# Four modulation chunks moved from the first input projection into the first attention

## The edit

The first projection takes six modulation chunks instead of ten. The seventh and the eighth are summed at the head of the first attention, between the latent norm and the first combine; the ninth and the tenth at its end, around the store of the first half of the last head group. The loads are asked for in the matching places of GpSimd's program.

```diff
-ADA_IN_GEMM = 10
-ADA_MIX = ADA_EARLY + ADA_IN_GEMM
+ADA_IN_GEMM = 6
+ADA_ATTN = ADA_EARLY + ADA_IN_GEMM
+ADA_MIX = ADA_ATTN + 4
...
-            for a in range(ADA_EARLY, ADA_MIX):
+            for a in range(ADA_EARLY, ADA_ATTN):
                 load_ada(a + ADA_RING)
             pool.wait_ge(lam_exp_in, 1)
             pool.memset(KI4, 0.0).then_inc(ki_cleared, 1)
             root(0, 4)
+            for a in range(ADA_ATTN, ADA_ATTN + 2):
+                load_ada(a + ADA_RING)
             for b in range(NB):
                 root(4, 8)
-            for a in range(ADA_MIX, ADA_FFN):
+            for a in range(ADA_ATTN + 2, ADA_FFN):
                 load_ada(a + ADA_RING)
...
-                    if g == 0 and p % 2 == 1:
+                    if g == 0 and p % 2 == 1 and ADA_EARLY + (p - SPLITS) // 2 < ADA_ATTN:
                         ada_step(ADA_EARLY + (p - SPLITS) // 2)
...
                 norm_latent(layer)
                 if layer == 0:
+                    ada_step(ADA_ATTN)
+                    ada_step(ADA_ATTN + 1)
+                if layer == 0:
                     lambdas()
                 combine(layer, 0)
...
+                if layer == 0:
+                    ada_step(ADA_ATTN + 2)
                 weights((0,))
                 xt_split_lo(t, 0)
                 store(layer, "C00")
+                if layer == 0:
+                    ada_step(ADA_ATTN + 3)
                 xt_split_lo(t, 1)
```

## The program it belongs to

```python
mod = jax.nn.silu(c) @ ada_w[l] + ada_b[l]
sh_m, sc_m, g_m, sh_f, sc_f, g_f = jnp.split(mod, 6, axis=-1)
hn = adaln(x, mix_norm_g[l], sh_m, sc_m)
(a_q, ..., d_v) = jnp.split(hn @ w_in[l], IN_SPLITS, axis=-1)
o_a = diff_attention(...)
o_b = latent_attention(...)
o_c = indexed_sparse_attention(...)
o_d = chunk_band_attention(...)
y = jnp.concatenate([o_a, o_b, o_c, o_d], axis=-1) @ w_out[l]
x = x + g_m[:, None, :] * y
hn = adaln(x, ffn_norm_g[l], sh_f, sc_f)
```

## Where the time went without the edit

| | |
|---|---|
| time before | 2189.4 us, median of 3 (2186.38 to 2190.78) |
| profiled execution | 2186.83 us, its span 2185.1 us |
| busy share of the span | TensorE 95%, VectorE 76%, ScalarE 61%, GpSimd 2% |
| granted TensorE clock, mean | 0.961 of full speed |
| DMA | 573.68 MB, 263 GB/s in the mean |

### Its profile

How to read it: one execution, slowest core, us unless ns; L and a number is a source line. 1 busy time by engine, 2 the same in 40 slices (tenths; PEclk the granted TensorE clock), 3 DMA queues, 4 the chain that set the end, 5 groups by cost and what they waited for, 6 DMA issues and landing times.

```text
span 2185.1 us, 26636 instructions
## 1 busy us (share of the span) xinstructions
PE 2074.9 (95%) x9734; PEld 1714.3 (78%) x9734; DVE 1665.5 (76%) x2029; ACT 1340.4 (61%) x1846; POOL 51.7 (2%) x84
## 2 busy tenths in 40 slices
PE   8978999997999999999999999999979999888998
PEld 7757788885778888888888888888858887777887
DVE  5776777776678989999898989989986555355554
ACT  4353444445358878788888878888854445464443
POOL 0000000000000000000000000000000000000000
PEclk8987999998699999999999999999989999989999
DMA  9913588580269999999999989999955554304551
GB/s 390 388 44 130 202 312 321 214 327 25 78 264 350 373 338 374 361 350 364 349 366 344 375 329 371 361 359 362 374 222 204 184 191 154 135 20 162 188 190 58
DMA packets 80615, 573.68 MB, mean 263 GB/s; under 512 B 9088, under 2 KB 9728, under 8 KB 12272
## 3 DMA queue, kind: packets, MB, share of 16 engines
q1 hardware_dynamic: 71264, 516.98, 62.2%
q0 software_dynamic: 6784, 48.66, 5.9%
q10 hardware_dynamic: 2448, 6.41, 0.8%
HBM read 570.97 MB, written 1.05 MB: 262 GB/s over the span
## 4 chain that ended last, share of the span: by engine, by line
PE 87%; DVE 7%; ACT 3%; DMA 2%; issue 1%; POOL 0%; ACTq 0%; DVEq 0%; POOLq 0%
PE ps L584 25%; PE ps L586 25%; PE ps L585 25%; DMA Z<-in_ada 1%; PE ps L535 1%; PE ps L826 1%; PE ps L855 1%; PE ps L1021 1%; PE ps L994 1%; ACT arena L1373 1%; PE ps L840 1%; PE ps L686 1%; DVE xt_words L1995 1%; PE ps L755 1%; DVE weights_low L1800 1%
## 5 line engine op out<-in xcount | busy, mean ns | idle before, releaser
L2256 DVE TENSOR_TENSOR weights_low<-ring,weights_high 128x1024 fp32r<-128x1024 f32 x668 | 797.3, 1223 | 48.6 <-ACT weights_high L1477 35.8
L1477 ACT ACTIVATE weights_high<-ring 128x1024 fp32r<-128x1024 f32 x668 | 706.4, 1060 | 93.6 <-PE ps L586 80.8
L584 PE MATMUL ps<-weights_high,xt_high 128*128 128x512 f32 x1832 | 736.0, 402 | 11.3 <-DVE weights_low L1800 3.2
L586 PE MATMUL ps<-weights_high,xt_low 128*128 128x512 f32 x1832 | 720.9, 393 | 0.0
L585 PE MATMUL ps<-weights_low,xt_high 128*128 128x512 f32 x1832 | 720.1, 393 | 0.0
L1171 ACT ACTIVATE weights_high<-ring 128x1024 fp32r<-128x1024 f32 x298 | 313.6, 1058 | 299.0 <-PE ps L586 293.2
L1800 DVE TENSOR_TENSOR weights_low<-ring,weights_high 128x1024 fp32r<-128x1024 f32 x298 | 362.2, 1223 | 175.8 <-ACT weights_high L1171 175.2
L584 PEld LDWEIGHTS ps<-weights_high,xt_high 128*128 128x128 f32 x1832 | 347.9, 190 | 82.4 <-DVE weights_low L1800 4.9
L586 PEld LDWEIGHTS ps<-weights_high,xt_low 128*128 128x128 f32 x1832 | 347.4, 190 | 74.0
L585 PEld LDWEIGHTS ps<-weights_low,xt_high 128*128 128x128 f32 x1832 | 348.0, 190 | 68.8 <-issue 0.8
L584 PE MATMUL ps<-weights_high,hT_high 128*128 128x512 f32 x688 | 268.5, 390 | 1.2 <-DVE hT_low L2266 1.2
(11 more groups left out here) (247 smaller groups left out, 1438.6 us busy)
## 6 DMA issues: line engine op xcount, KB each, us to landing
ring<-in_stream SPq DMA_DIRECT2D x483, 1024.0 KB, 4.9
Z<-in_ada POOLq DMA_DIRECT2D x40, 1024.0 KB, 6.3
Z<-in_ada SPq DMA_DIRECT2D x4, 1024.0 KB, 11.5
ring<-in_ada SPq DMA_DIRECT2D x2, 1024.0 KB, 18.5
arena<-in_ada SPq DMA_DIRECT2D x2, 1024.0 KB, 25.5
Z<-in_na POOLq DMA_DIRECT2D x1, 2048.0 KB, 7.6
Z<-in_dil POOLq DMA_DIRECT2D x1, 2048.0 KB, 11.9
band<-in_band ACTq DMA_DIRECT2D x2, 768.0 KB, 16.1
```

Source lines behind the costliest of these rows:

```text
L584: nc.tensor.matmul(out, xh, wh, start=n, stop=False, skip_group_check=True)
L586: return nc.tensor.matmul(out, xl, wh, start=False, stop=last, skip_group_check=True)
L1477: act.activation(WH[:, slot, :], raw, ACT.Copy).then_inc(m["hi_ready"], 1)
L2256: nc.vector.tensor_tensor(WL[:, slot, :], raw, WH[:, slot, :].bitcast(F32), ALU.subtract).then_inc(m["lo_ready"], 1)
```

## Expected

The prediction took TensorE to bound the projection from about 85 us and VectorE to be nearly full in the attention. About 3 us at the head plus 0.3 us at the end gave +3.3 us, or 2192.7 us, between 2187 and 2198 us.

## Measured

Change in run time: +0.21%.

The changed kernel took 2191.97 us (median) against 2186.32 us of the kernel before beside it: the ratio is 1.0021, with a 95% interval from 1.0011 to 1.0031.

The account below looks back on a forecast made before the run.

Parts of the forecast that it names:

- Nothing off for the projection: First projection: the four steps leaving it, 2 x 1.28 us of VectorE each, were hidden under TensorE, so no gain.
- The end is covered: Attention's end: the two steps there fall into waits, such as one of 3.44 us; 0.3 us added.
- Part of the idle time behind the combine isn't free: Attention's head: of VectorE's 3.53 us idle, TensorE's turn (0.61 us) and ScalarE's Relu (0.61 us) must follow the later combine.
- the time of the index sum: Attention's head: the first index sum would start near 129.7 us instead of 126.78 us, about 3 us later.
- The mis-sized term: Attention behind the first index sum: the delay of about 3 us is carried down a VectorE chain with few gaps.
- The faster way: Projection ends and output projection's chunks arrive earlier, the attention hides all its steps: about 2184 us; chance of faster 0.13.

## Review

### Why the prediction was right

The cause of the 0.21% is the place of two modulation steps: they stand ahead of the first combine, for which TensorE and ScalarE wait. With the change, the stretch of the attention from the latent norm's root to the second query block's root takes 47.03 and 49.77 us in two executions, against 40.98 us before. With only this pair moved it takes 46.37 us, and the kernel 2189.62 us, 1.0014 of the kernel before (1.0001 to 1.0026). With the same pair behind the combine the stretch takes 42.07 and 42.08 us, and in a comparison side by side the kernel then took 2185.19 us, 0.9995 of the kernel before (0.9982 to 1.0008), where the changed kernel took 2191.61 us, 1.0021 (1.0010 to 1.0032). Another measurement of the kernel with the pair behind the combine gave 2188.13 us, 1.0015 (1.0003 to 1.0027). The two intervals meet from 1.0003 to 1.0008, or 0.7 to 1.7 us, so some 1 us of the loss may remain there.

- **"Nothing off for the projection" held.** The prediction said that TensorE ran without a gap from about 85 us on and that the loads which waited lay ahead of the part that changes. After the change VectorE's work from 100 to 110 us fell from 7.85 to 1.29 us and the traffic from 348 to 109 GB/s, at an unchanged granted clock of 1.00. The latent norm's root, the first mark behind the projection, stood at 118.43 us before and between 117.4 and 119.8 us in all the kernels with fewer chunks there. The projection's last matmul started at 109.58 us before, at 108.20 us after, and at 108.4 to 110.1 us in the other traces with fewer chunks. So the term is nothing to within 1.4 us; part of that is the clock ahead of the part that changes, and with one trace of the kernel before the rest isn't settled. A chain of waits that names the loads, as it did up to 78 us, says nothing of the loads behind that point.
- **"The end is covered" held.** With only the two steps at the attention's end moved the kernel took 0.9992 of the time before (0.9981 to 1.0003), and VectorE still waited 0.82 us where it had waited 3.44 us.
- **"Part of the idle time behind the combine isn't free" held; the time of the index sum came out near by luck.** The prediction had the combine end near 128.4 us and, past TensorE's turn and ScalarE's Relu, the first index sum start near 129.7 us. That order held, and the index sum started at 129.56 us, against 126.78 us before. But the combine ended at 127.72 us, as the latent norm's root came 0.76 us earlier in this execution, and from there the index sum took 1.84 us instead of the forecast 1.3 us: the turn, at half clock, took 1.12 us, where the prediction had 0.61 us. Counted from the norm's root the delay was 3.5 us, not 3 us.
- **The mis-sized term is what came behind it.** The prediction carried its 3 us unchanged down VectorE's chain. After the change TensorE waited 3.54 us for the combine, and its next work ran at a granted clock of 0.50 instead of 1.00: latent queries of 2.77 and 2.93 us instead of 1.56 us each, a score of 2.08 us instead of 1.13 us. VectorE then waited 0.82 us for the score and 1.66 us for the output products, waits that the kernel before doesn't have there, and the stretch became 6.05 us longer, not 3 us. All three traces with the pair ahead of the combine have such a wait of TensorE (3.40 to 3.99 us) and queries of 2.77 us behind it; in the five others there is no wait there, and the queries took 1.51 to 1.69 us. With the pair behind the combine the clock was 1.00 from 128 to 132 us. The Trainium skill, page "TensorE: Matmul & The Clock Gate", section "What's actually happening", says that the reduced rate is the default, and that activity releases it. These traces agree: the clock fell in the wait, stood at 0.50 from 128 to 136 us while TensorE worked, and was at 1.00 from 138 us on.
- **Why the total was near all the same.** The forecast 2192.7 us lies 0.7 us from the measured 2191.97 us partly by luck: it was counted from 2189.4 us, the median of three executions, and beside the changed kernel the kernel before took 2186.32 us. In the profiled executions the stages behind took back 3.5 us up to the end of the output projection and then lost 3.5 us; the first of these was the moment at which the clock rose, as told below. The measured ratio, 2.4 to 6.8 us, holds both the forecast 3.3 us and the 6.05 us. That a sum came out near is no proof of its terms here.
- **The faster way fell.** The rival was that the projection ends earlier and the attention hides its steps. With the moved steps cut to one column, all loads in their new places, the kernel took 0.9992 of the time before (0.9982 to 1.0001): VectorE's time was the loss, and under it lay no gain that is clear of the noise; by the projection's last matmul it is 1.4 us at most.

What the second half of the attention and the output projection add differs from one execution to the next. From the second query block's root to the output projection's end the kernel before took 68.43 us, the changed kernel 64.96 us in one execution and 67.71 us in another, the kernel with the pair behind the combine 68.35 and 64.94 us. It is the moment at which TensorE's clock rises: in the traces near 65 us the last sixteen matmuls of the attention took 2.2 to 2.4 us and the first of the output projection 0.48 us, at full clock; in those near 68 us they took 3.7 us and 0.77 us, at half clock. As one kernel shows both, this isn't the change.

Left open: what comes behind the output projection. From there to the end of the span the kernel before took 1957.3 us and the changed one 1960.7 and 1961.2 us. The kernel with only the two steps at the attention's end moved, which was no slower than the kernel before, took 1960.8 us there, so these 3.5 us don't go with the loss; with one execution of the kernel before in a profile it isn't settled what they are.

### What to carry to other kernels

Before work is moved into another stage, ask whether the engine that is to lose it sets the pace at that very point: here the loads ended the waits up to 78 us, and the change took its loads from behind that. Idle time of an engine lies behind some operation of its own; here work put ahead of that operation delayed the others and found the wait gone or moved, and the same work put behind it filled the wait. And a wait that is handed on to TensorE can cost more than its length, by the clock that follows.

### What the runs showed of the hardware

After waits of 3.40, 3.54 and 3.99 us TensorE's next matmuls ran at half clock, at 2.77 us for four of 128x384 instead of 1.56 us; without such a wait they took 1.51 to 1.69 us. Behind shorter waits it went either way: in the first projection a matmul behind a wait of 2.17 us ran at full clock (0.47 us, the pair behind the combine), one behind 2.21 us at half clock (0.77 us, the moved steps on one column). The changed kernel had 47.03 us in the attention's stretch in one execution and 49.77 us in another, in both with the slow queries. The Trainium skill, page "TensorE: Matmul & The Clock Gate", section "What's actually happening", says that how much work runs at the lower rate varies from run to run of one kernel. These traces agree: with no change of the code the stretch from the second query block's root to the output projection's end took 64.94 us in one execution and 68.35 us in another, and the last sixteen matmuls of the attention in it 2.23 us at full clock and 3.67 us at half clock.
